# Splitting the experts' first weight units ahead of the row list

## The edit

Five edits. ScalarE rounds units 2 and 3 (and 1, where it stood anyway) at the end of the routing, ahead of slot 0's tokens instead of behind them. VectorE makes the remainders of units 1 and 2 directly behind that of unit 0, ahead of the copy of the list to `at_row`. Unit 3's remainder moves ahead of slot 1's tokens. On SP the load of unit 6 waits no more for the remainder of unit 2 but for unit 2's arrival, since unit 2 lies in `raw_third` and the buffer that unit 6 fills is not the one unit 2 is read from.

```diff
@@ route_scalar
             for c in range(6, KC):
                 copy_embedded(act, c)
+            for u in (1, 2, 3):
+                unit_hi(act, u)
@@ route_vector
-            unit_lo(dve, 0)
+            for u in (0, 1, 2):
+                unit_lo(dve, u)
             dve.wait_ge(E["e_matched"], LISTED)
@@ moe_sync, load
-                if u >= 4:
+                if u == 6:
+                    sp.wait_ge(E["e_in2"], 32)
+                elif u >= 4:
                     wait_unit_lo(sp, u - 4)
@@ moe_scalar
-            unit_hi(act, 1)
             tokens_hi(0)
-            unit_hi(act, 2)
-            unit_hi(act, 3)
             tokens_hi(1)
@@ moe_vector
             tokens_lo(0)
-            unit_lo(dve, 1)
             route_late(dve)
-            unit_lo(dve, 2)
+            unit_lo(dve, 3)
             tokens_lo(1)
-            unit_lo(dve, 3)
```

## What the kernel has to compute

```python
def hierarchical_moe(h, w_rg, b_rg, w_re, b_re, w_gate, w_up, w_down):
    ...                                    # top-1 group of 4, then top-2 experts of its 4
    combine = jnp.sum(jax.nn.one_hot(global_idx, N_EXPERTS, dtype=jnp.float32)
                      * gate[..., None], axis=1)
    a = jnp.einsum('td,edf->tef', ht, w_gate)      # 16 experts, 1024 x 256 each
    u = jnp.einsum('td,edf->tef', ht, w_up)
    hid = jax.nn.silu(a) * u * combine[..., None].astype(ht.dtype)
    out = jnp.einsum('tef,efd->td', hid, w_down)
    return out.reshape(b, s, d)
```

## The kernel as it stood

| | |
|---|---|
| median of 3 runs | 1580.21 us |
| the profiled execution | 1581.27 us, its span 1579.5 us |
| PE busy | 1530.9 us (97%) |
| DVE busy | 950.4 us (60%) |
| ACT busy | 772.6 us (49%) |
| POOL busy | 133.6 us (8%) |
| moved by DMA | 232.63 MB, mean 147 GB/s |

### One profiled run, no edit

The page is one execution under the profiler, slowest core; times in us unless marked ns, Lnnn a source line. Parts: engine busy times, 40 slices in busy tenths (PEclk is TensorE's granted clock), DMA queues, the critical chain, the costliest instruction groups (busy, mean ns, idle before and its releaser), DMA issues.

```text
span 1579.5 us, 19585 instructions
## 1 busy us (share of the span) xinstructions
PE 1530.9 (97%) x7533; PEld 1240.2 (79%) x7533; DVE 950.4 (60%) x1145; ACT 772.6 (49%) x925; POOL 133.6 (8%) x127
## 2 busy tenths in 40 slices
PE   6999999999999999989999999999999999999998
PEld 5767777788777778877788888887887888888887
DVE  5547777444688888887555353444466665565555
ACT  5554555233577778766624343443135443443344
POOL 1101011000032333200200000000000000000000
PEclk9999999999999999999999999999999999999999
DMA  5468653325289999842422312223322233233222
GB/s 156 147 228 265 214 162 112 100 80 177 86 303 361 350 343 357 302 142 85 160 87 61 93 53 88 80 70 133 107 81 78 84 105 107 80 106 106 80 87 74
DMA packets 184345, 232.63 MB, mean 147 GB/s; under 512 B 13498, under 2 KB 152054, under 8 KB 182991
## 3 DMA queue, kind: packets, MB, share of 16 engines
q1 hardware_dynamic: 175168, 216.96, 41.2%
q0 software_dynamic: 8624, 14.51, 2.8%
q10 hardware_dynamic: 479, 0.16, 0.0%
HBM read 226.52 MB, written 18.37 MB: 155 GB/s over the span
## 4 chain that ended last, share of the span: by engine, by line
PE 87%; DVE 5%; ACT 4%; issue 2%; DMA 1%; ACTq 0%; POOL 0%; DVEq 0%
PE psum L459 21%; PE psum L461 21%; PE psum L460 21%; PE psum L1974 2%; PE psum L1976 2%; PE psum L1975 2%; PE psum L2001 1%; PE psum L1950 1%; PE psum L2003 1%; PE psum L2002 1%; ACT w_hi L432 1%; PE psum L1337 1%; PE psum L1339 1%; PE psum L1338 1%; DVE pre L539 1%
## 5 line engine op out<-in xcount | busy, mean ns | idle before, releaser
L459 PE MATMUL psum<-h_hi,w_hi 128*128 128x512 f32 x1160 | 462.4, 399 | 6.6 <-DVE h_lo L546 3.1
L461 PE MATMUL psum<-h_hi,w_lo 128*128 128x512 f32 x1160 | 452.7, 390 | 0.0
L460 PE MATMUL psum<-h_lo,w_hi 128*128 128x512 f32 x1160 | 452.5, 390 | 0.0
L436 DVE TENSOR_TENSOR w_lo<-raw,w_hi 128x2048 fp32r<-128x2048 f32 (+1 forms) x98 | 222.4, 2270 | 233.0 <-ACT w_hi L432 233.0
L459 PEld LDWEIGHTS psum<-h_hi,w_hi 128*128 128x128 f32 x1160 | 218.2, 188 | 65.5 <-issue 16.7
L461 PEld LDWEIGHTS psum<-h_hi,w_lo 128*128 128x128 f32 x1160 | 218.1, 188 | 46.4
L460 PEld LDWEIGHTS psum<-h_lo,w_hi 128*128 128x128 f32 x1160 | 218.4, 188 | 44.7 <-issue 1.9
L432 ACT ACTIVATE w_hi<-raw 128x2048 fp32r<-128x2048 f32 (+2 forms) x98 | 184.1, 1879 | 64.5 <-PE psum L461 64.3
L489 ACT ACTIVATE sq<-x 128x512 f32<-128x512 f32 x56 | 35.2, 631 | 145.2 <-DVE x L1452 81.7
L1922 DVE TENSOR_TENSOR w_lo_more<-raw_more,w_hi_more 128x2048 fp32r<-128x2048 f32 x33 | 75.5, 2288 | 18.0 <-ACT w_hi_more L1915 17.9
L1922 DVE TENSOR_TENSOR w_lo<-raw,w_hi 128x2048 fp32r<-128x2048 f32 x34 | 77.8, 2287 | 12.7 <-ACT w_hi L1915 12.4
(11 more groups left out here) (449 smaller groups left out, 2592.7 us busy)
## 6 DMA issues: line engine op xcount, KB each, us to landing
raw<-in_w_up SPq DMA_DIRECT2D x67, 512.0 KB, 8.0
raw<-in_w_in SPq DMA_DIRECT2D x18, 1024.0 KB
raw<-in_w_in SPq DMA_DIRECT2D x33, 512.0 KB
raw_more<-in_w_down SPq DMA_DIRECT2D x24, 512.0 KB, 6.1
raw<-in_w_gate SPq DMA_DIRECT2D x23, 512.0 KB, 5.4
raw<-in_w_down SPq DMA_DIRECT2D x22, 512.0 KB, 5.7
raw_more<-in_w_gate SPq DMA_DIRECT2D x21, 512.0 KB, 5.4
raw_more<-in_w_up SPq DMA_DIRECT2D x21, 512.0 KB, 8.0
```

The costliest lines, as they stand in the source:

```text
L436: dve.tensor_tensor(w_lo[j][:, 0:tiles, :], raw[j][:, 0:tiles, :], w_hi[j][:, 0:tiles, :].bitcast(F32), ALU.subtract).then_inc(G["lo_ready ...
L459: pe.matmul(to, w_hi[j][:, tile, :], hi_k, start=(k == 0), stop=False)
L460: pe.matmul(to, w_hi[j][:, tile, :], lo_k, start=False, stop=False)
L461: return pe.matmul(to, w_lo[j][:, tile, :], hi_k, start=False, stop=last)
```

## A guess before measuring

It took TensorE's chain of waits to bound the kernel, the first step hanging on VectorE's chain from `at_row` to `share`. Terms 3.3 - 1.3 + 0.6 = +2.6 us gave 1582.8 us from 1580.2; range 1578.5 to 1587.5.

## Measured

Run time stayed within half a per cent, up by 0.22%.

Eleven runs of the changed kernel have a median of 1584.89 us (1582.10 to 1586.66), eleven of the kernel before, on the same chips, 1581.33 us (1579.16 to 1582.98). The ratio is 1.0022 with a 95% interval of 1.0013 to 1.0031: about 3.5 us slower (2.1 to 4.9). The profiled execution of the changed kernel is the fastest of its eleven, 1582.1 us with a span of 1580.4 us, so its span can't be set against that of before; its parts can. All that stands ahead of the change came 1.71 us sooner in it (the remainder of unit 0 starts at 429.04 instead of 430.75), which is what the kernel before lost between 20 and 30 us, where TensorE's clock happened to fall (granted 0.83 there, 1.00 in the changed one: 10 x 0.17 = 1.7 us).

What follows compares the result with a forecast made beforehand.

Steps and rivals of the forecast that it cites:

- +3.3 at slot 1: At slot 1's turning on TensorE: everything from there on 3.3 us late (1.6 to 4.9).
- -1.3 of head start: Unit 8 lands sooner because SyncE's queue is emptier: 1.3 us gained, of 0 to 2.7.
- the first rival: Gather of slot 1 fully slowed and the clock falls once more: +5.3, 1585.5 us; chance 0.39.
- ScalarE's part: Rounding units 2 and 3 ahead of slot 0's tokens fits into 4.88 us of idle time: cost 0, gain 0.
- VectorE's part: Two more remainders ahead of `at_row` start it, `share` and the gather 1.63 us later; unit 3's remainder costs 0.
- The gather, taken as 6.7 us: Slot 1's gather meets the loads of units 5 and 6 and lands 6.7 us after issue, between 5.0 and 8.3.
- these two estimates: Gather's landing: near 445.4 if it shares DMA engines with the loads, near 446.8 if it stands behind them.
- The rival in which the early loads win: From unit 8 on the head start returns in full at the down products: -2.8 or -4.5, about 1576 us; chance 0.11.
- The clock, +0.6 us: Two added TensorE waits may each bring a 1.7 us clock loss, one old fall could go: +0.6 for all.
- The wait at the first down product: TensorE's wait ahead of step 0's first down product hangs on silu and stays about 1.9 us.
- the signs named beforehand: In the changed profile: `at_row` 1.6 us later, 2.2 us idle, early loads, gather landing in 5 to 8.3, 1.9 us wait kept.
- Two ends of the range: From the early loads' milder end (-1.7) to the slowed gather with both clock falls (+7.3): 1578.5 to 1587.5 us.

Runs made afterwards that it cites:

- the one with held loads: Changed kernel with unit 5's load and all behind it held until the first two gathers have landed: ratio 1.0031 to the kernel before.
- the two held variants: Changed kernel with loads from unit 5 on held until both gathers landed: 1.0031; the same plus four unread products ahead of `share`: 1.0010.
- the table loaded early: Kernel before with an unread one-column silu on ScalarE ahead of slot 1's tokens, so the function table is loaded there: ratio 0.9991.
- one remainder ahead: Changed kernel with only unit 1's remainder ahead of `at_row`, unit 2's behind the late routing; loads early: 1.0049; with unit 6's old wait: 1.0002.
- the two variants that are slower still: Changed kernel with only unit 1's remainder ahead of `at_row`: 1.0049; changed kernel with four unread products ahead of `share`: 1.0046.
- both suspects out: Changed kernel with only unit 1's remainder ahead of `at_row`, and loads from unit 5 on held until the first two gathers landed: ratio 1.0000.
- unit 6's edit alone: Kernel before with only one edit, unit 6's load waiting for unit 2's arrival: ratio 1.0005.

## Review

### Why the prediction was right, point by point

The forecast was 2.6 us slower (1580.2 to 1582.8); measured are 3.5 (2.1 to 4.9). The sign and the range held, and the two main mechanisms are there. The single terms are less good than their sum, and that the sum came out is in part luck: +3.3 at slot 1 was 5.3 in the profile, -1.3 of head start was nothing in the waits, and at the end of the stage the profile is 2.65 behind only because the kernel before had two clock falls there (3.4 us) that this execution lacked. The gather went as in the first rival ("fully slowed"), not as in the forecast. The 3.5 us of the medians stand between the two sums, 2.6 and 5.3, nearer to the forecast's.

- ScalarE's part at 0: shown by its own run, 1.0004.
- VectorE's part, 1.63 us at `at_row`: measured 1.61 (6.61 against 5.00 relative) and an idle time of 2.19 us ahead of `share` where 2.23 were worked out. But the text let it add to the gather's lateness. With loads ahead the gather lands at nearly the same time whether it starts 1.6 us sooner or later (one pair of profiles), so here the shift hides. Without the early loads it costs 1.6 us together with the held loads' own price (1.0010), and 4.9 where the clock falls with it (1.0031).
- The gather, taken as 6.7 us, bounds 5.0 to 8.3: it was 8.8 from its start to the turning, past the upper bound. This is the term that was mis-sized. The bound was too low by the kernel before itself: its trace has three gathers within the stream, with 8.3, 8.7 and 8.1 us to landing (issued at 445.15, 450.81 and 463.9), not 8.3 for "every" one; and 9.6 and 10.5 us were seen in variants with two units ahead. That "the stream ends before the gather would" and so takes the middle was the wrong step: the stream thinned out at about 442.5 us in the change's profile and the rows landed 3 us behind that. Everything from slot 1 on was 5.3 us late in the profile, not 3.3. As to the Trainium skill's rule (DMA: Bandwidth & Descriptors, Queues, rings and completion order) that each engine takes turns between its queues: the landing was hardly moved by the gather's own start (17.00 and 16.85 relative, starts 1.6 apart), which is how it would be if the gather stood behind the loads. In the forecast's own count 8.8 us from the start of 438.88 is 447.6, nearer to the estimate for a gather that stands behind the loads (446.8) than to the one for taking turns (445.4). The text gave no working for these two estimates. No run here watches single packets, so the rule itself isn't refuted; the estimate made with it was too low.
- The head start, taken as 1.3 of up to 2.7 us: at unit 8 it is there (6.6 us or less to its landing, 7.7 before), but no wait behind it shrinks. The waits at the down products summed to 11.6 us, not less than 11.1, and the DMA engines ran dry before unit 8 could be issued. The prediction had the reason in hand ("that doesn't come sooner") and gave it too much all the same. The rival in which the early loads win fails on this. Unit 7 came 14.54 us behind the start of the remainders, at 445.3 by the forecast's count and not 443.7: VectorE waited 2.26 us for `share`, which ran at half clock.
- The clock, +0.6 us: the wait of 2.2 us did bring a fall in the change's profile and in the one with held loads (0.50 from 437 to 443 us in the one, from 441 to 447 us in the other). The odds were read from three waits of about 2 us, of which two had a fall behind them; the same trace has a fourth, the longest, without one (2.06 us ahead of the down product at 517.59, clock 1.00 up to 522 us). In the change most of it is covered by the wait for the gather, as the text thought possible; uncovered it is a large part of the 3.3 us between the two held variants.
- The wait at the first down product stays: 1.88 us, predicted about 1.9. That it hangs on silu is shown by the table loaded early (0.61 us).
- Of the signs named beforehand all came but one: the gather was outside its 5 to 8.3 us. Two ends of the range don't follow from the terms: +7.3 should be 4.9 + 3.4 - 1.3 = 7.0, and no sum gives -1.7, as the early loads' milder end was -2.8. The result lies inside with either.

What is shown by the times: without the second remainder and without the early loads the loss is gone (1.0000), and with one remainder ahead it is enough to keep unit 6 behind the gather (1.0002 against 1.0049). What is open: how the 3.5 us divide between the gather and the clock, and how the 4 us between the change and the two variants that are slower still do; the profiles point to where the half clock falls, each in one execution. The gather's time behind one and two loads rests on one profile for each placing. Whether unit 7, which goes out before the gather lands in all the slow cases, adds to it was not tried.

### What to carry to other kernels

An engine's idle time ahead of a short, critical instruction can be filled only up to its length: 2.7 us take one remainder of 2.2, not two. A transfer issued early isn't free either. Look at which small transfer on the critical path will now stand behind it, and at whether the buffers behind it let the head start go on; here they were all full soon after, and the early loads only lost. And before removing an idle time of TensorE, ask what it waits for next: here that came no sooner, and the idle time was only moved, and the clock's fall with it.

### What the runs showed of the hardware that was not expected

- A gather that takes 5.1 to 5.7 us to its use with no load ahead took 8.0 to 10.5 us behind two 1 MB loads issued 1 to 4 us before it, 7.0 behind one such load issued 2.0 us before, and again 5.1 behind one issued 3.1 us before.
- Falls of TensorE's clock to the lower level were seen behind idle times of 4.59, 4.07, 2.71, 2.2 and 2.15 us, and in three profiles with no more than 0.60 us of idle time at `share` (one remainder ahead, both suspects out, unit 6's edit alone). Behind the 1.9 us at the first down product it fell in the kernel before and in four variants, and not in the changed kernel and four others. It stayed at the lower level for 3 to some 6 us at a time. Whether a given idle time brings a fall was not to be told beforehand.
